# Side steps ahead of the weights' split, norms summed by a matrix of ones, and wide matmuls grouped, in a three-block network

## The edit

In the three `splits` helpers only VectorE's and ScalarE's change: where two side steps belong to a chunk, the even one now comes before the split and the odd one after it. TensorE's order of steps stays. The RMS norm of the heads and the layer norm of the convolution are summed with a full 128 x 128 matrix of ones as the stationary operand, so each sum arrives on all partitions at once; the separate spreading matmuls and the small tiles between them go, and the roots are taken on whole tiles by ScalarE. The query's norm goes into the decay (`t_gq`). The last level of the inverse makes one of its two products. The 31-tap convolution's steps are dealt out by `filling`. Some slots move by one to three steps. In a wide tile all 512-column matmuls of a chunk come before its 256-column ones.

```diff
-    SHORT, BUILD, INVERSE, VALUES, OUT, CONV = 48, (92, 108), (118, 130), (124, 138), 142, 153
+    SHORT, BUILD, INVERSE, VALUES, OUT, CONV = 48, (92, 108), (118, 130), (124, 138), 142, 150
...
                     if kind == "wide":
                         for k in range(CH):
                             for e in range(width // P):
-                                wv = [v[:, s, k, e * P:(e + 1) * P] for v in (w_hi, w_lo)]
-                                first = pe.matmul(ps[:, at + e, :], wv[0],
+                                first = pe.matmul(ps[:, at + e, :], w_hi[:, s, k, e * P:(e + 1) * P],
                                                   x_both[:, c * CH + k].rearrange("p h s -> p (h s)"), start=(c == 0 and k == 0), stop=False)
-                                last = pe.matmul(ps[:, at + e, 0:S], wv[1], x_hi[:, c * CH + k, :], start=False,
-                                                 stop=(c == chunks - 1 and k == CH - 1))
                                 if k == 0 and e == 0:
                                     first.then_inc(w_used[(g + c - 1) % RING], 1)
+                        for k in range(CH):
+                            for e in range(width // P):
+                                last = pe.matmul(ps[:, at + e, 0:S], w_lo[:, s, k, e * P:(e + 1) * P], x_hi[:, c * CH + k, :],
+                                                 start=False, stop=(c == chunks - 1 and k == CH - 1))
...
-                    for m in range(4):
+                    for m in range(4 if lv < 6 else 0):
                         pe.matmul(ps[:, 6 - 2 * e, m * P:(m + 1) * P], d_tt[:, 8 * f + 4 * e + m], d_xs[:, 4 * e + m],
...
-                if at == 5:
+                if at == 8:
                     pe.wait_ge(os_act, 1)
-                    for t in range(2):
-                        for h in range(GD_H):
-                            i = t * 8 + h
-                            last = pe.matmul(ps[:, 4, i:i + 1], d_osq[:, h, t * P:(t + 1) * P], ones[:, 0:1], start=True, stop=True)
-                    last.then_inc(vn_mm, 1)
-                if at == 9:
-                    pe.wait_ge(os_act, 3)
-                    for h in range(GD_H):
-                        for t in range(2):
-                            o = ps[:, 4 + h // 2, (h % 2) * S + t * P:(h % 2) * S + (t + 1) * P]
-                            last = pe.matmul(o, t_os[:, t, h:h + 1].to_broadcast([P, P]), ident, start=True, stop=True)
-                    last.then_inc(vn_mm, 1)
+                    for half in range(2):
+                        for j in range(2):
+                            i = 2 * half + j
+                            last = pe.matmul(ps[:, 4 + i, :], ones[:], d_osq[:, 2 * i:2 * i + 2].rearrange("p a s -> p (a s)"),
+                                             start=True, stop=True)
+                        last.then_inc(vn_mm, 1)
...
                 def channel_sums(b, src):
-                    for t in range(2):
-                        for i in range(8):
-                            last = pe.matmul(ps[:, b, t:t + 1], src[:, i, t * P:(t + 1) * P], ones[:, 0:1],
-                                             start=(i == 0), stop=(i == 7))
-                    return last
+                    for i in range(8):
+                        last = pe.matmul(ps[:, b, 0:S], ones[:], src[:, i], start=(i == 0), stop=(i == 7))
+                    last.then_inc(norm_mm, 1)
...
                 for c in range(AHEAD, AHEAD + sec.chunks):
                     if before is not None:
                         before(c - AHEAD)
+                    if halves and side is not None:
+                        next(side)
                     split(sec.chunk(u, c), sec.more(it), c % sec.chunks * CH if hidden else None)
                     if side is not None and (c - AHEAD) % every == every - 1:
                         next(side)
-                        if halves:
-                            next(side)
...
-                        if at == Slots.SHORT + 16 * t + 8:
+                        if at == Slots.SHORT + 16 * t + 7:
                             short_silu(t)
...
-                    if at < 32 or at % 16 not in (0, 2, 4, 6):
+                    for _ in range(filling(at)):
                         next(wide, None)
...
+            def filling(at):
+
+                if at < Slots.SHORT:
+                    return 1
+                if at < Slots.INVERSE[0]:
+                    return int(at % 16 not in (0, 1, 2, 3, 4, 6))
+                return 2 if at % 2 and not 128 <= at < 136 else 1
...
-                    for m, b in ((d_t, 6), (d_tt, 7)):
+                    for m, b in ((d_t, 6), (d_tt, 7)) if lv < 6 else ((d_tt, 7),):
...
-                if at == 2:
+                if at == 3:
                     dve.wait_ge(norm_mm, 1)
-                    tsc(t_mu, ps[:, 4, 0:2], 1.0 / 1024, ALU.mult).then_inc(norm_vec, 1)
-                if at == 3:
-                    dve.wait_ge(norm_mm, 2)
-                    tt(c_acc, c_acc, ps[:, 5:6, 0:S].to_broadcast([P, 8, S]), ALU.subtract).then_inc(norm_vec, 1)
-                if at == 6:
-                    dve.wait_ge(norm_mm, 4)
-                    dve.wait_ge(norm_act, 1)
+                    stt(c_acc, ps[:, 4:5, 0:S].to_broadcast([P, 8, S]), -1.0 / 1024, c_acc, ALU.mult, ALU.add).then_inc(norm_vec, 1)
+                if at == 8:
+                    dve.wait_ge(norm_act, 2)
                     for f in range(2):
                         v = c_acc[:, 4 * f:4 * f + 4]
-                        tt(v, v, ps[:, 7:8, 0:S].to_broadcast([P, 4, S]), ALU.mult).then_inc(crs_done, 1)
+                        tt(v, v, c_sq[:, 0:1].to_broadcast([P, 4, S]), ALU.mult).then_inc(crs_done, 1)
```

More of the change, by code:

```diff
@@ L334, in build @@
             "vn_mm", "vn_ready", "vb_cut", "o_low", "o_high", "os_act"))
-        os_vec, ospread_used = (sem(k) for k in (
-            "os_vec", "ospread_used"))
         y2_done, y2_hi = sem("y2_done"), sem("y2_hi")
@@ L388, in build @@
         t_ln = tiny[:, 184:216].rearrange("p (f w t c) -> p f w t c", f=2, w=2, t=2)
-        t_lc, t_ic, t_os = (tiny[:, 216 + 16 * k:232 + 16 * k].rearrange("p (t c) -> p t c", t=2) for k in range(3))
-        t_mu, t_rs = tiny[:, 264:266], tiny[:, 266:268]
+        t_gq, t_gw = tiny[:, 216:232].rearrange("p (t c) -> p t c", t=2), tiny[:, 232:233]
         hid = area(0, D_FF3 // P, S)
@@ L968, in second_mixers @@
                     for f in range(2):
-                        if at == (106, 120)[f]:
+                        if at == (104, 120)[f]:
                             turn_first_level(f)
@@ L997, in narrow_step @@
                     last.then_inc(ba_mm, 1)
-                if at == Slots.CUM:
+                if at == Slots.CUM + 1:
                     pe.wait_ge(g_ready, 1)
@@ L1021, in spread_gates @@
                     pe.wait_ge(t_ready, 1)
-                for m, g in enumerate((t_gc, t_gl)):
+                for m, g in enumerate((t_gq, t_gl)):
                     for t in range(2):
@@ L1151, in conv_norm_step @@
-                if at == 1:
-                    pe.wait_ge(ospread_used, 1)
-                    pe.wait_ge(norm_vec, 1)
-                    channel_sums(4, c_acc).then_inc(norm_mm, 1)
-                if at == 2:
-                    pe.wait_ge(norm_vec, 2)
-                    spread(5, t_mu).then_inc(norm_mm, 1)
-                if at == 4:
+                    for i in range(8):
+                        last = pe.matmul(ps[:, b, 0:S], ones[:], src[:, i], start=(i == 0), stop=(i == 7))
+                    last.then_inc(norm_mm, 1)
@@ L1159, in conv_norm_step @@
+                if at == 2:
+                    pe.wait_ge(os_act, 2)
+                    pe.wait_ge(norm_vec, 1)
+                    channel_sums(4, c_acc)
+                if at == 6:
                     pe.wait_ge(norm_act, 1)
[L1160 to L1163, removed]
+                    channel_sums(5, c_sq)
             hidden = lambda c, s: (h_hi[:, s], h_lo[:, s])
@@ L1617, in second_mixers @@
                     for t in range(6):
-                        if at == Slots.SHORT + 16 * t + 8:
+                        if at == Slots.SHORT + 16 * t + 7:
                             short_silu(t)
                     for f in range(2):
-                        if at == (91, 107)[f]:
+                        if at == (90, 106)[f]:
                             act.wait_ge(sums2_ready, 3 + f)
@@ L1624, in second_mixers @@
                                            bias=eps_rms).then_inc(ln2_ready, 1)
-                        if at == (107, 121)[f]:
+                        if at == (105, 121)[f]:
                             act.wait_ge(t_turned, f + 1)
@@ L1631, in second_mixers @@
                                 level_middle(f, lv)
[L1632 to L1637, removed]
                     for h in range(GD_H):
@@ L1677, in output_step @@
                     act.activation(d_osq, y2[:, 8:16], ACT.Square).then_inc(os_act, 1)
-                if at == 7:
```

(55 more changed lines are left out.)

## The computation

```python
def second_block(x, ...):
    u = einsum('bsd,dc->bsc', x, w_in)          # 2 x 1024 conv, 3 x 1024 qkv, 1024 z, 16 gates
    conv_out = silu(layer_norm(causal_depthwise_conv(u_val * sigmoid(u_gate), dw_w) + dw_b))   # 31 taps
    q, k, v = silu(causal_depthwise_conv(qkv, sc_w))                                          # 4 taps, 8 heads
    q, k = l2norm(q), l2norm(k)
    o = chunk_gated_delta_rule(q, k, v, g, beta)   # solves (I + L) per head, L strictly lower
    gdn_out = rms_norm(o, norm_w) * silu(z)
    x = layer_norm(alpha * x + concat([conv_out, gdn_out]) @ w_out, ln1_g, ln1_b)
    gu = x @ w_gate_up                             # 2048 -> 11264
    return layer_norm(alpha * x + (silu(gu[..., :D_FF]) * gu[..., D_FF:]) @ w_down, ln2_g, ln2_b)
# third_block: other mixers, then x @ w_up with w_up 2048 -> 8192, relu squared, @ w_down
```

## The kernel as it stood

| what | value |
|---|---|
| timed runs | 3645.97 us (3643.39 to 3655.18) |
| profiled execution | 3656.94 us, its span 3655.0 us |
| mean granted TensorE clock | 0.973 |
| TensorE matmuls busy | 3482.9 us (95%) |
| VectorE busy | 2219.1 us (61%) |
| ScalarE busy | 1629.1 us (45%) |
| wide matmuls of 512 columns (L619) | 2432, 400 ns mean |
| wide matmuls of 256 columns (L621) | 2432, 281 ns mean |
| DMA | 608.85 MB, mean 167 GB/s |

### Profiler output for the unedited kernel

How to read it: one execution, slowest core, us unless ns; L and a number is a source line. 1 busy time by engine, 2 the same in 40 slices (tenths; PEclk the granted TensorE clock), 3 DMA queues, 4 the chain that set the end, 5 groups by cost and what they waited for, 6 DMA issues and landing times.

```text
span 3655.0 us, 50818 instructions
## 1 busy us (share of the span) xinstructions
PE 3482.9 (95%) x20488; PEld 3094.0 (85%) x20488; DVE 2219.1 (61%) x2886; ACT 1629.1 (45%) x1924; POOL 6.3 (0%) x9
## 2 busy tenths in 40 slices
PE   8999999999989876799999999989999999999998
PEld 8898998888789876787888888889999788888886
DVE  6667555555568864356555556776766654446766
ACT  4345544444334421244444455543445344556554
POOL 0000000000000000000000000000000000000000
PEclk9999999999999888899999999999999999999999
DMA  6454566666645421154555565554545655556554
GB/s 196 124 164 150 158 192 204 201 196 196 214 133 151 120 60 35 52 190 160 185 184 184 184 210 194 195 156 130 167 143 160 198 174 187 185 184 213 191 195 150
DMA packets 324180, 608.85 MB, mean 167 GB/s; under 512 B 28253, under 2 KB 42591, under 8 KB 322728
## 3 DMA queue, kind: packets, MB, share of 16 engines
q1 hardware_dynamic: 317640, 587.45, 50.6%
q10 hardware_dynamic: 6368, 19.01, 1.4%
HBM read 604.29 MB, written 2.10 MB: 166 GB/s over the span
## 4 chain that ended last, share of the span: by engine, by line
PE 87%; DVE 7%; ACT 3%; issue 2%; DMA 1%; SPq 0%; ACTq 0%; DVEq 0%
PE ps L596 19%; PE ps L598 18%; PE ps L597 18%; PE ps L619 16%; PE ps L621 8%; DVE w_lo L1801 2%; ACT w_hi L1276 2%; DVE arena L1807 1%; DVE arena L1801 1%; PE ps L1073 1%; DVE xtok L1807 1%; PE ps L1089 1%; PE ps L1092 1%; DMA ring<-in_w_in 0%; PE ps L905 0%
## 5 line engine op out<-in xcount | busy, mean ns | idle before, releaser
L1801 DVE TENSOR_TENSOR w_lo<-ring,w_hi 128x1024 fp32r<-128x1024 f32 (+2 forms) x1136 | 1366.1, 1209 | 1266.5 <-ACT w_hi L1276 1086.2
L1276 ACT ACTIVATE w_hi<-ring 128x1024 fp32r<-128x1024 f32 (+2 forms) x1136 | 1182.5, 1047 | 1629.6 <-PE ps L596 1224.3
L619 PE MATMUL ps<-x_both,w_hi 128*128 128x512 f32 x2432 | 863.3, 400 | 0.5 <-DVE w_lo L1801 0.5
L596 PE MATMUL ps<-x_both,w_hi 128*128 128x256 f32 x2368 | 695.5, 294 | 2.0 <-DVE kif_lo L1801 1.2
L621 PE MATMUL ps<-x_both,w_lo 128*128 128x256 f32 x2432 | 684.3, 281 | 0.0
L597 PE MATMUL ps<-x_both,w_hi 128*128 128x256 f32 x2368 | 682.8, 288 | 0.0
L598 PE MATMUL ps<-x_both,w_lo 128*128 128x256 f32 x2368 | 681.9, 288 | 0.0
L619 PEld LDWEIGHTS ps<-x_both,w_hi 128*128 128x128 f32 x2432 | 458.6, 189 | 115.3 <-issue 1.1
L596 PEld LDWEIGHTS ps<-x_both,w_hi 128*128 128x128 f32 x2368 | 468.2, 198 | 7.4 <-issue 5.5
L597 PEld LDWEIGHTS ps<-x_both,w_hi 128*128 128x128 f32 x2368 | 467.9, 198 | 0.4 <-issue 0.2
L598 PEld LDWEIGHTS ps<-x_both,w_lo 128*128 128x128 f32 x2368 | 467.3, 197 | 0.0
(11 more groups left out here) (357 smaller groups left out, 3308.4 us busy)
## 6 DMA issues: line engine op xcount, KB each, us to landing
ring<-in_w_in SPq DMA_DIRECT2D x416, 512.0 KB, 3.5
ring<-in_w_down SPq DMA_DIRECT2D x216, 512.0 KB, 4.5
ring<-in_w_gate_up SPq DMA_DIRECT2D x176, 512.0 KB, 4.2
ring<-in_w_up SPq DMA_DIRECT2D x128, 512.0 KB, 4.0
ring<-in_w_out SPq DMA_DIRECT2D x64, 512.0 KB, 4.6
ring<-in_w_branch SPq DMA_DIRECT2D x36, 512.0 KB, 4.0
ring<-in_w_in SPq DMA_DIRECT2D x48, 384.0 KB, 3.0
ring<-in_w_o SPq DMA_DIRECT2D x32, 512.0 KB, 4.2
```

Of the source, the lines that this page charges most:

```text
L596: first = pe.matmul(out, left[0], right[0], start=start, stop=False)
L619: first = pe.matmul(ps[:, at + e, :], wv[0], x_both[:, c * CH + k].rearrange("p h s -> p (h s)"), start=(c == 0 and k == 0), stop=False)
L1276: last = act.activation(w_hi[:, s, :, 0:width], ring[:, s, :, 0:width], ACT.Copy)
L1801: return dve.tensor_tensor(o, a, b, op)
```

## Forecast, written ahead of the run

TensorE, 95% busy, was taken to bound the kernel. Terms of 48 (levels), 3 (last level), 20 (norms and short sums) and 17 (wide matmuls) sum to 88 us, shaded to 3560 us, range 3515 to 3600.

## Timing with the edit

The changed kernel takes 3509.12 us (3508.64 to 3510.13); the kernel before, over the runs beside it, 3645.8 us.

What follows compares the result with a forecast made beforehand.

Steps and rivals of the forecast that it cites:

- The levels: Twelve inverse levels, second block: subtraction ahead of the weights' remainder saves 3.5 us wait and about 1.5 slow clock each, 60.
- the last level's halved products: Last level of the inverse: halving its products and subtractions gives 3 us more.
- The cut: Twelve inverse levels: 60 us counted as 48, since VectorE has little slack, near 8 us of a period of about 9.
- Short sums, output norms and output idle: Second block: output norms lose round trips in a stretch idling 10.4 us; with shorter waits for short sums, 20 us.
- The norms by a matrix of ones: Output norms: 32 one-column products and 32 spreads become four wide ones; part of the 20 us.
- The wide matmuls: Wide tiles: grouping equal column counts takes a pair from 0.352 to 0.345 us, 2432 x 0.007 = 17 us.
- The shading by 2 us: Whole kernel: the forecast time shaded to 3560 us after the terms summed to 88 us.
- The way it could have ended slower: Even step delays the remainder 1.23 us on 112 split chunks: 138 us against 88 gained, 3696; slower by over 0.3%: 0.04.

## Review

### Why the prediction was right in its main mechanism and wrong in its sizes

The main cause was foreseen: at the end of each level of the inverse TensorE waits for VectorE's subtraction, and that stood in VectorE's queue behind the remainder of a later chunk of weights (`w_lo`), which waits for ScalarE and, through it, for TensorE's next chunk. Putting VectorE's old order back in the levels alone took their stretch from 104.5 to 170.1 us and the kernel from 3509.12 to 3580.36; the new order as the only change took the old kernel from 3644.88 to 3543.08. In the traces the new order alone brings 110.1 of the 136.2 us that the whole change gains up to the first wide matmul (the up-projections' matmuls of 512 columns). The Trainium skill's page "PSUM — Partial Sum Buffer", in the section "Engine vs sequencer instructions", calls the queues of VectorE and ScalarE strictly first in, first out. The trace of the kernel before agrees: the operands of the subtraction were there at about 1345.5 us, and it ran at 1348.17, directly behind the remainder of 1347.03.

The forecast was 86 us, 3560 with 3515 to 3600; it came out as 136.7. The step that failed most is the term of 20 us for all of the second block's gain outside the levels: by the traces it is 68.1 us, as much as in the levels, and 43.4 of it come with the new order alone. The prediction had counted the effect of the order in the levels, and it acts in the other stretches too. By its terms:

- **The levels, sized 60 and then cut to 48, plus 3 for the last level's halved products: 68.1 measured.** The size before the cut was nearly right. Idle time fell by 44.7 us (3.7 a level, forecast 3.5) and busy time by 23.4; the 32 products left out account for about 3.6 of that at 0.11 us each, and the remaining 19.9, or 1.7 a level (forecast 1.5), go with the granted clock, up from 0.86 to 1.00. The cut was the error. It held that VectorE, with near 8 us of work in a period of about 9, would become the next limit. VectorE is indeed busy 95.6 of 104.5 us there, but the period came out at 8.7 us and TensorE idles only 4.5 us in twelve levels: here the work that filled VectorE's slack cost next to nothing. With the new order alone the levels already took 105.9 us.
- **Short sums, output norms and output idle, sized 20 together: 68.1 measured.** Up to the first product of the levels the change gains 40.2 us: 14.0 ahead of the first sum of squares behind the short convolutions, 26.2 from there on. Another 23.9 lie behind the value products and 4.0 between. The forecast took a few waits for sums from there and put the clock that each wait brings at nothing. In the stretch from the first sum of squares to the levels, idle time fell by 11.5 us and busy time by 14.7 with 934 matmuls against 933, the clock rising from 0.88 to 0.99. The order alone already brings 32.4 of the 40.2.
- **The norms by a matrix of ones, in the same 20.** Behind the value products the full change takes 142.2 us, the old kernel with only the new order 158.9 and without it 166.1. No run took the norm sums by themselves, so how the 16.7 us between the first two divide between the sums, the slots and the dealing of the convolution is open.
- **The wide matmuls, sized 17: nothing measurable.** Grouped alone in the old kernel, the ratio was 0.9994 (0.9981 to 1.0006). The step that failed here took the pace of one execution, 0.352 us a pair, for the pace of the code; in the kernel with only the new order the same alternating matmuls ran at 0.345. Grouped ones ran at 0.348, where the forecast had 0.345.
- **The shading by 2 us and a narrow lower bound.** Two terms had been sized too small, and the bound of 3515 left no room for that.
- **The way it could have ended slower**, the remainder coming late by 1.23 us on 112 chunks, did not happen: with chunks split three ahead, TensorE waits 0.5 us in all for a remainder from 1000 to 1560 us of the kernel after.

On the clock: before the first product of an old level TensorE idled some 3.5 us, and from 1335.9 to 1341.8 us, behind such a wait, the granted clock was 0.50, the lower of its two levels (1.2 in place of 2.4 GHz). There matmuls of 256 columns followed each other at 0.21 us; at a clock of 1.00, a few microseconds later, at 0.12:

```profile
1335.90:1341.80 5.90, 5.90 (x27) 5.90 (x28) 2.92 (x6) 1.19 (x2) 0.00 (x0) 0.50 0.08 31
1342.00:1347.00 5.00, 5.00 (x46) 4.95 (x44) 0.00 (x0) 1.06 (x1) 0.00 (x0) 1.00 0.00 0
```

```profile
1340.10 0.41 PE L596 MATMUL ps<-x_both,w_hi 128*128 128x256 f32 x1
1340.31 0.41 PE L597 MATMUL ps<-x_both,w_hi 128*128 128x256 f32 x1
...
1345.68 0.28 PE L597 MATMUL ps<-x_both,w_hi 128*128 128x256 f32 x1
1345.80 0.28 PE L598 MATMUL ps<-x_both,w_lo 128*128 128x256 f32 x1
```

The Trainium skill's page "TensorE: Matmul & The Clock Gate", in the section "What's actually happening", names the same two levels; the granted clocks of 0.50 and 1.00 in this trace agree.

### What to carry to other kernels

Where an engine's queue holds both a helper's work for a later chunk and a result that another engine is waiting for now, the result goes first, provided the later work has lookahead to spare; read it from the timeline, by finding what ran on the engine between the moment the result's operands were there and the moment its instruction started. A wait on TensorE is priced with the slow clock behind it: in the levels here 1.7 us for every 3.7 us of wait. An order that is changed everywhere is priced in every stretch where it acts, not only where its effect was first seen. Before a pace read from one execution is priced over thousands of matmuls, a second execution of the same instructions should show it too.

### What the hardware showed that was not expected

Matmuls of 512 and 256 columns in float32r, taken in turn, had no fixed pace: 568 in 100 us in the execution traced of the kernel before and 579 in that of the same code with only the side steps' order changed, both at a granted clock of 1.00 with TensorE busy throughout. Over 2432 pairs that is 16 us; from the first wide matmul to the end the two traces differ by 15.5 us (1992.9 and 1977.4), and the old kernel's 17 runs spread over 20. Grouped eight by eight they made 574 to 576 in all four kernels traced with them, whose time from there to the end was 1981.6 to 1983.3 us. The spread shrank too: 5.7 us over 12 runs with the grouping alone and 1.5 to 3.6 us over 4 runs of each of the three others, against 18.3 us over 4 runs of the old kernel with only the new order. That the pace of the pairs makes the whole of the spread is likely but not shown, as only profiled executions show the pace. What sets it from one execution to the next stays open.
